# Two transformer blocks on one core: layers written out, first weights split first, norm sums a job later, feed-forward evictions as steps of their own

## The chip, the cores and the metric

The kernel runs on one core of one Trainium2 chip. The metric is the device time of one execution in microseconds; the median of a few runs is compared. The engines are named as in the profile: PE is TensorE, DVE is VectorE, ACT is ScalarE, POOL is GpSimd and SP is SyncE, which issues the DMAs of the weights.

## The reference

Everything is float32. There are 256 tokens of width 1024. The "first block" runs for two layers, then the "second block" for two layers.

```python
# first block, one layer
h = rms_norm(x, attn_norm) @ w_in              # queries, keys, values of three attentions
mix = [mla(h, 6 heads), diff_attention(h, 4 heads), gqa(h, 6 heads)]
x = x + mix @ w_o
gate, up = split(rms_norm(x, ffn_norm) @ w_gate_up)      # 2816 wide each
x = x + (silu(gate) * up) @ w_down
# second block, one layer
h = rms_norm(x) @ w_in                          # pool, conv, attention inputs, three gates
merged = g0 * pool(a) @ wa + g1 * (b_b * conv3(b_c * b_x)) @ wb + g2 * dilated_attention(q, k, v) @ wc
x = x + rms_norm(merged @ w_out)
x = x + rms_norm(memory_attention(rms_norm(x), rms_norm(mem)) @ w_mo)
ua, ub = split(rms_norm(x) @ w_up)              # 2816 wide each
x = x + rms_norm((silu(conv3(ua)) * ub) @ w_down)
```

## The kernel before, in words

**Weights.** All weight matrices are packed in HBM as chunks of 128 partitions by up to 1536 float32, 72 chunks for a layer of the first block and 104 for one of the second. SP loads them in order into a ring of five raw tiles (RAW). Each chunk is split in two: ACT copies it to weights_hi in a shorter format (`split_hi`, L607), and weights_lo is raw minus weights_hi, made by DVE (`split_lo`, L618) or, for the chunks in the plan's set `of_pool`, by POOL (`pool_lo`, L631). Four split slots exist (SPLIT), and the copy of chunk c waits until PE has used chunk c-4. Activations are split in the same way (x_hi, x_lo, hidden_hi, hidden_lo), and each product of a block is three matmuls: lo weights by hi input, hi weights by lo input, hi by hi (L705, L707, L708). A chunk of twelve 128x128 blocks feeds 36 matmuls.

**Jobs.** The work is a list of steps, `order_a` and `order_b`, that each engine walks in the same order, in its own instruction stream. The main step is a "job": a product of 256 output features, 48 matmuls for eight input blocks. Within a job's step ACT copies and DVE and POOL subtract all chunks up to two past the job's last one. An engine executes in order, so the place of an operation in the list decides what stands behind it.

**Norms at the start of a part.** The first job after a norm is written by `first_products` (L664, L667, and L673 for the lo input): it multiplies the unnormalised x (times gain). "front" makes x_hi (ACT, L855) and x_lo; "squares" makes the squares; POOL and DVE add them (`pool_norm`, `vector_adds`, L801 and L804), PE sums over partitions ("mean", L873), DVE makes the factor that is applied at the eviction. In the list "mean" stands after the second job and does the DVE additions as well, "factor" one job later. For the first layers' norms the copies of chunk 0 and 1 stand behind the first half of the fronts, chunk 0 and 1's lo parts are POOL's.

**Feed-forward.** There are eleven pairs of jobs, gate_i and up_i (first block) or ua_i and ub_i (second). Their PSUM tiles go round in a ring of three banks with all other jobs. One job late, DVE reads bank gate_i into merge_part (`vector_gate`, L1401), ACT takes tanh (L1389), DVE makes gated, scaled and hidden (L1408, L1411, L1414), ACT makes hidden_hi (L1394) and DVE hidden_lo (L1421). In the second block there is a convolution between: DVE L1944, ACT tap2 L1928, four DVE taps L1952, ACT tanh L1935, DVE L1959, L1962, L1965, ACT hidden_hi L1937, DVE hidden_lo L1972. Within a job's step, DVE does this before the job's `split_lo`; ACT does it after the job's `split_hi`:

```python
elif kind == "job":                                  # vector_b
    if name.startswith("ua") and name != "ua0":
        vector_up(dve, l, int(name[2:]) - 1)
    elif name.startswith("ub") and name != "ub0":
        vector_taps(dve, l, int(name[2:]) - 1)
    split_lo(pl, dve, l, pl.last_chunk(name) + 2)
```

The jobs down0 to down3 (132 matmuls each) follow, with `root_table` (an ACT table load, L742) ahead of them.

**Branches of the second block.** After q, k and v come a0 and a1 (input of the pool branch), bx01 to bc2 (of the convolution), and the gates gate0 to gate11, between which the dilated attention is done. DVE makes the pool windows (L2252 to L2268) and the convolution (L2276 to L2288) there. In this block POOL has only the chunks 0 and 1 and, in the products ma0 to mc3, every second chunk.

**Layers.** The two layers of a block are a hardware loop on every engine (`Fori`), with waits against registers. At the start of a layer DVE waits for all of x of the layer before, then copies the layer's gains to layer_gains (L1532 in the first block, L2111 in the second); ACT's first front waits for that copy.

Of the kernel before, what the change touches and what calls it, by code (L numbers as in the profile page):

```python
# [196 lines left out]
def first_jobs(stream):  # L197
# [11 lines left out]
    job("ckv", "w_in", "x", cols(C_KV, 2), full)  # L209
    job("kr", "w_in", "x", [[(C_KR - NOPE, MLA_QK)]], full)  # L210
    for name, first in (("dq0", C_DQ), ("dk0", C_DK), ("g0", C_GQ), ("g1", C_GQ + T), ("dq1", C_DQ + T), ("dk1", C_DK + T)):
        job(name, "w_in", "x", cols(first, 2), full)
# [125 lines left out]
class Signals:  # L338
# [4 lines left out]
    def __init__(self, ctx, nc, known, before=None, layers=1):  # L343
        self.ctx, self.nc, self.known, self.before, self.layers = ctx, nc, known or {}, before, layers
        self.sems = before.sems if before else {}
        self.marks, self.credit, self.last, self.writing = {}, {}, {}, None
# [6 lines left out]
    def mark(self, what, key=0):  # L353
        keys = self.marks.setdefault(what, [])
        assert key not in keys, (what, key)
        keys.append(key)
        self.last[self.writing] = what, key
        return self.sem(what), 1
# [4 lines left out]

    def previous(self, layer, what):

        return self.sem(what), layer * len(self.known.get(what, "?")) + self.start(what)
# [24 lines left out]
def transformer(nc, known, stream_a, jobs_a, stream_b, jobs_b, const_at,  # L391
                x_in, mem_in, pos_in, w_a, w_b, gains_a, gains_b, consts, out):
    ctx = ExitStack()
    with ctx:
# [64 lines left out]
        LA = place("layer_gains_a", na)  # L459
        LB = place("layer_gains_b", nb)  # L460
# [97 lines left out]
        mix_bank = [out_bank, turn_bank[1]]  # L558

# [10 lines left out]
        class Plan:  # L570
# [3 lines left out]
            def __init__(self, number, s, stream, jobs, uses, operands):  # L574
                self.number, self.s, self.stream, self.jobs = number, s, stream, jobs
                self.uses = {name: n for n, (name, _) in enumerate(uses)}
                self.freed = [f for _, f in uses]
                self.operands = operands


                self.of_pool = set()

            def bank(self, name):
                return bank[self.uses[name] % BANKS]
# [49 lines left out]
        def start_use(pl, pe, l, name):  # L634
            n = pl.uses[name]
            assert n == pl.next_use, (name, n, pl.next_use)
            pl.next_use += 1
            if n >= BANKS:
                pe.wait_ge(*pl.s.at(l, *pl.freed[n - BANKS]))
            return bank[n % BANKS]  # L640
# [205 lines left out]
        def scalar_front(pl, act, l, tag, i, gains, ready):  # L846

            s = pl.s
            if tag == "n1":
                act.wait_ge(*s.at(l, "gains"))  # L850
# [219 lines left out]
        def gain_a(name, k=0):  # L1070
            return LA[:, ga[name] + k:ga[name] + k + 1]
# [10 lines left out]
        order_a = [("front", ("n1", i)) for i in range(4)] + [("squares", "n1")]  # L1082
        order_a += [("job", "cq0"), ("job", "cq1"), ("mean", "n1"), ("job", "ckv"), ("factor", "n1"), ("job", "kr"), ("job", "dq0")]
# [44 lines left out]
        for kind, name in order_a:  # L1128
# [22 lines left out]
            "h": (HH, HL, lambda k: ("hidden_lo", k))})  # L1151
        plan_a.of_pool = {0, 1} | plan_a.chunk_range("dk0", "part2")
        for i in range(3):
            plan_a.uses[f"o{i}"] = plan_a.uses[f"part{i}"]
# [146 lines left out]
        def tensor_a(pe, l):  # L1301
            A.writing = "tensor"
# [3 lines left out]
            for kind, name in order_a:  # L1306
# [49 lines left out]
                elif kind == "pair_out":  # L1356
                    tensor_pair_out(pe, l, name)
                elif kind == "dif_sum":
# [65 lines left out]
        def scalar_a(act, l):  # L1424
            A.writing = "scalar"
            pl, s = plan_a, A
            pl.hi_next = 0
            for kind, name in order_a:
                if kind == "front":
# [5 lines left out]
                    elif i == 0:  # L1435
                        split_hi(pl, act, l, 0)
                elif kind == "squares":
                    split_hi(pl, act, l, 1)
# [13 lines left out]
                if kind == "job":  # L1452
# [35 lines left out]
                    elif name.startswith("gate") and name != "gate0":  # L1488
                        scalar_tanh(act, l, int(name[4:]) - 1)
                    elif name.startswith("up") and name != "up0":  # L1490
                        scalar_hidden(act, l, int(name[2:]) - 1)
                elif kind == "ffn_end":
                    scalar_tanh(act, l, name)
                    scalar_hidden(act, l, name)
                elif kind == "latent":
# [30 lines left out]
        def vector_a(dve, l):  # L1526
            A.writing = "vector"
# [5 lines left out]
            dve.wait_ge(*s.at(l, "gains"))  # L1533
            nc.vector.tensor_tensor(ROW[:, 40:42], LA[:, ga["diff_lq1"]:ga["diff_lq1"] + 2], LA[:, ga["diff_lk1"]:ga["diff_lk1"] + 2],
                                    ALU.mult).then_inc(*s.mark("lam_prod"))
            nc.vector.tensor_tensor(DOUT, gain_a("diff_out_gain"), gain_a("lambda_rest"), ALU.mult).then_inc(*s.mark("dout"))
            for g, (scaled, factor) in Q_GAINS.items():
                ins = nc.vector.tensor_scalar(scaled, gain_a(g), factor, None, ALU.mult)
            ins.then_inc(*s.mark("scaled_gains"))
            for kind, name in order_a:  # L1540
# [4 lines left out]
                if kind == "front":  # L1545
                    tag, i = name
                    vector_front(pl, dve, l, tag, i, lambda k: gain_a("attn_norm" if tag == "n1" else "ffn_norm", k))
                elif kind == "mean":
                    vector_adds(pl, dve, l, name)
# [3 lines left out]
                elif kind == "ffn_end":  # L1553
                    vector_gate(dve, l, name)
                    vector_hidden(dve, l, name)
                    vector_hidden_lo(dve, l, name)
                elif kind == "spread":
# [11 lines left out]
                elif kind == "job":  # L1569
                    if name.startswith("gate") and name != "gate0":  # L1570
                        vector_gate(dve, l, int(name[4:]) - 1)
                    elif name.startswith("up") and name != "up0":
                        vector_hidden(dve, l, int(name[2:]) - 1)
# [21 lines left out]
                    elif name.startswith("up") and name != "up0":  # L1595
                        vector_hidden_lo(dve, l, int(name[2:]) - 1)
# [67 lines left out]
        def gain_b(name, k=0, rows=P):  # L1664
            return LB[0:rows, gb[name] + k:gb[name] + k + 1]

        order_b = [("front", ("n1", i)) for i in range(4)] + [("squares", "n1")]
        order_b += [("job", "q0"), ("job", "k0"), ("mean", "n1"), ("job", "q1"), ("factor", "n1"), ("turn", "q0"), ("job", "k1"), ("turn", "k0"),
# [20 lines left out]
        order_b += [("front", ("n3", i)) for i in range(4)] + [("squares", "n3"), ("job", "ua0"), ("mean", "n3"), ("job", "ub0"), ("factor", "n3")]  # L1689
        for i in range(1, KF2 // 2):  # L1690
            order_b += [("job", f"ua{i}"), ("job", f"ub{i}")]
        order_b += [("ffn_end", KF2 // 2 - 1)]
# [757 lines left out]
```

## Time and profile before

| | us |
|---|---|
| median of three runs | 1921.43 (1918.64 to 1923.13) |
| the profiled execution, its own time | 1928.54 |
| its span | 1926.7 |
| granted TensorE clock, mean, of full speed | 0.958 |
| PE busy | 1782.0 (92%) |
| DVE, ACT, POOL busy | 1210.9 (63%), 904.3 (47%), 228.8 (12%) |

The profile is of one execution. The span is what its engines' first and last instruction enclose, 1.84 us less than the execution's own time. Busy time of PE includes matmuls that run at half clock. Idle time of an engine other than PE matters only where PE waits for it.

### The profile page before, as it was taken

Reading aid. Unit: us, or ns where it says so; the run is one execution under the profiler, and the core shown is the slowest. Engines: PE = TensorE matmul, PEld = TensorE weight load, DVE = VectorE, ACT = ScalarE, POOL = GpSimd, SP = SyncE. Lnnn points to the kernel's source line nnn. Section 1 sums busy time; section 2 is a strip of 40 time slices with the busy share of each in tenths; the row PEclk is TensorE's granted clock in tenths of the full one; section 3 lists DMA queues with packets and bytes.
Section 4 is the critical chain, followed back from the end, with each engine's and each line's share of the span. In section 5 each row is a group of like instructions: output and inputs, shape, how many; then the busy total and the mean of one; then the engine's idle time right before and its main releaser. Section 6 shows DMA issues by size and latency. Waiting matters only on the chain.

```text
span 1926.7 us, 35232 instructions
## 1 busy us (share of the span) xinstructions
PE 1782.0 (92%) x13736; PEld 1695.9 (88%) x13736; DVE 1210.9 (63%) x1654; ACT 904.3 (47%) x1275; POOL 228.8 (12%) x104
## 2 busy tenths in 40 slices
PE   6998999989998999989999888999799998879997
PEld 6876999989787999989899878999689898879997
DVE  4655577544665766366757757784567657758863
ACT  4454544434555444343443655544434445555542
POOL 3521200015411000010002200000200021010000
PEclk9988999989989999999999998999899999989999
DMA  6320455534212554554434433554344344424551
GB/s 235 118 66 28 158 193 181 185 112 157 94 44 72 197 183 154 181 181 147 138 130 164 153 121 132 166 196 149 135 161 163 105 152 162 153 97 160 195 173 50
DMA packets 52447, 276.60 MB, mean 144 GB/s; under 512 B 5936, under 2 KB 6320, under 8 KB 51888
## 3 DMA queue, kind: packets, MB, share of 16 engines
q1 hardware_dynamic: 51984, 272.14, 41.9%
q8 instruction: 114, 1.87, 0.4%
q10 hardware_dynamic: 288, 2.10, 0.3%
q14 instruction: 61, 0.50, 0.1%
HBM read 273.16 MB, written 1.05 MB: 142 GB/s over the span
## 4 chain that ended last, share of the span: by engine, by line
PE 68%; issue 17%; DVE 9%; ACT 5%; POOL 1%; DVEq 0%; ACTq 0%; POOLq 0%
PE bank L705 17%; PE bank L707 17%; PE bank L708 16%; DVE weights_lo L618 2%; PE scores L1212 2%; ACT weights_hi L607 2%; PE bank L1351 1%; PE bank L1348 1%; PE heads L1227 1%; PE heads L1803 1%; PE bank L714 1%; PE turned L1204 1%; PE bank L716 1%; PE bank L717 1%; PE bank L664 1%
## 5 line engine op out<-in xcount | busy, mean ns | idle before, releaser
L705 PE MATMUL bank<-x_hi,weights_lo 128*128 128x256 f32 (+1 forms) x2512 | 725.4, 289 | 13.4 <-DVE gates L2166 5.1
L707 PE MATMUL bank<-x_lo,weights_hi 128*128 128x256 f32 (+1 forms) x2512 | 715.9, 285 | 0.0
L708 PE MATMUL bank<-x_hi,weights_hi 128*128 128x256 f32 (+1 forms) x2512 | 715.4, 285 | 0.0
L618 DVE TENSOR_TENSOR weights_lo<-raw,weights_hi 128x1536 fp32r<-128x1536 f32 (+2 forms) x302 | 522.0, 1749 | 259.1 <-ACT weights_hi L607 258.6
L607 ACT ACTIVATE weights_hi<-raw 128x1536 fp32r<-128x1536 f32 (+3 forms) x352 | 501.0, 1442 | 259.3 <-PE bank L708 178.1
L705 PEld LDWEIGHTS bank<-x_hi,weights_lo 128*128 128x128 f32 (+1 forms) x2512 | 485.0, 193 | 23.4 <-issue 5.9
L707 PEld LDWEIGHTS bank<-x_lo,weights_hi 128*128 128x128 f32 (+1 forms) x2512 | 485.4, 193 | 2.1 <-issue 2.0
L708 PEld LDWEIGHTS bank<-x_hi,weights_hi 128*128 128x128 f32 (+1 forms) x2512 | 485.2, 193 | 0.0
L631 POOL TENSOR_TENSOR weights_lo<-raw,weights_hi 128x1536 fp32r<-128x1536 f32 (+4 forms) x50 | 165.3, 3316 | 1053.6 <-ACT weights_hi L607 1053.5
L705 PE MATMUL bank<-hidden_hi,weights_lo 128*128 128x256 f32 x704 | 198.0, 281 | 6.6 <-DVE weights_lo L618 5.1
L707 PE MATMUL bank<-hidden_lo,weights_hi 128*128 128x256 f32 x704 | 197.4, 280 | 0.0
L708 PE MATMUL bank<-hidden_hi,weights_hi 128*128 128x256 f32 x704 | 197.2, 280 | 0.0
L705 PEld LDWEIGHTS bank<-hidden_hi,weights_lo 128*128 128x128 f32 x704 | 133.0, 189 | 7.4 <-DVE weights_lo L618 5.5
L708 PEld LDWEIGHTS bank<-hidden_hi,weights_hi 128*128 128x128 f32 x704 | 132.8, 189 | 0.0
L707 PEld LDWEIGHTS bank<-hidden_lo,weights_hi 128*128 128x128 f32 x704 | 132.7, 188 | 0.0
L780 POOL TENSOR_TENSOR squares<-squares 128x512 f32<-128x512 f32 x28 | 41.4, 1478 | 557.8 <-ACT squares L1906 462.6
L664 PE MATMUL bank<-x_hi,weights_lo 128*128 128x256 f32 x160 | 55.3, 364 | 47.4 <-POOL weights_lo L631 40.3
L664 PEld LDWEIGHTS bank<-x_hi,weights_lo 128*128 128x128 f32 x160 | 40.9, 256 | 50.8 <-ACT x_hi L855 47.5
L1276 ACT ACTIVATE probs<-scores,row,head_factor 128x256 f32<-128x256 f32 x80 | 44.1, 561 | 49.8 <-DVE row L1244 49.8
L705 PE MATMUL bank<-mix_hi,weights_lo 128*128 128x256 f32 (+1 forms) x220 | 65.7, 299 | 0.0
L707 PE MATMUL bank<-mix_lo,weights_hi 128*128 128x256 f32 (+1 forms) x220 | 62.9, 286 | 0.0
L708 PE MATMUL bank<-mix_hi,weights_hi 128*128 128x256 f32 (+1 forms) x220 | 62.6, 285 | 0.0
(315 smaller groups left out, 2616.0 us busy)
## 6 DMA issues: line engine op xcount, KB each, us to landing
raw<-in_w_b SPq DMA_DIRECT2D x194, 768.0 KB, 4.7
raw<-in_w_a SPq DMA_DIRECT2D x122, 768.0 KB, 4.4
raw<-in_w_a SPq DMA_DIRECT2D x14, 512.0 KB, 3.6
raw<-in_w_b SPq DMA_DIRECT2D x10, 512.0 KB, 4.1
mem<-in_mem ACTq DMA_DIRECT2D x2, 1024.0 KB, 4.9
raw<-in_w_a SPq DMA_DIRECT2D x2, 752.0 KB, 4.1
raw<-in_w_b SPq DMA_DIRECT2D x2, 752.0 KB, 4.5
raw<-in_w_b SPq DMA_DIRECT2D x2, 720.0 KB, 5.1
```

The lines of the kernel that those rows point to most:

```text
L607: nc.scalar.activation(whi[c % SPLIT][:, 0:n], raw[c % RAW][:, 0:n], ACT.Copy).then_inc(*s.mark("weights_hi", c))
L618: nc.vector.tensor_tensor(wlo[c % SPLIT][:, 0:n], raw[c % RAW][:, 0:n], whi[c % SPLIT][:, 0:n].bitcast(F32), ALU.subtract).then_inc(*s.mar ...
L631: nc.gpsimd.tensor_tensor(wlo[c % SPLIT][:, 0:n], raw[c % RAW][:, 0:n], whi[c % SPLIT][:, 0:n].bitcast(F32), ALU.subtract).then_inc(*s.mar ...
L664: ins = nc.tensor.matmul(dst, wlo[c % SPLIT][0:rows, o:o + width], hi[0:rows, k, :], start=(n == 0), stop=False, skip_group_check=True)
L705: ins = nc.tensor.matmul(dst, wl, xh, start=start, stop=False, skip_group_check=skip)
L707: nc.tensor.matmul(dst, wh, xl, start=False, stop=False, skip_group_check=skip)
L708: ins = nc.tensor.matmul(dst, wh, xh, start=False, stop=stop, skip_group_check=skip)
L714: ins = nc.tensor.matmul(dst, xl, wh, start=first, stop=False, skip_group_check=True)
L716: nc.tensor.matmul(dst, xh, wl, start=False, stop=False, skip_group_check=True)
L780: nc.gpsimd.tensor_tensor(sq[:, 0:2, :], sq[:, 0:2, :], sq[:, 2 * n:2 * n + 2, :], ALU.add).then_inc(*s.mark("sq_pairs", (tag, n)))
L1212: ins = nc.tensor.matmul(score_bank[c][:, m * T:(m + 1) * T], q[:, m * P:(m + 1) * P], k, start=True, stop=True)
L1276: ins = nc.scalar.activation(PA[c][:, m, :], score_bank[c][:, m * T:(m + 1) * T], ACT.Exp, scale=f[:, m:m + 1], bias=ROW[:, r + m:r + m + ...
```

## The change

1. The layers are written out in Python: no `Fori`, waits on constants, gains read in place (the copies at L1532 and L2111 and the wait for all of x are gone; the small products of gains stand in "squares").
2. A new step "first_chunks" ahead of the fronts: ACT copies chunks 0 and 1 and POOL subtracts them; "squares" then copies two chunks more than before, ahead of the squares.
3. The sums of the norms: DVE's additions in a step "adds", PE's sum and the root in "mean" one job later, "factor" one job later again. In n1 of the second block only the additions move, to one job earlier. `pool_norm` stands at "adds". The job dq0 goes ahead of kr.
4. Feed-forward: the evictions are the steps "ffn_in" (gate or ua, tanh or tap2) and "ffn_out" (the rest), behind a job's step, so behind its `split_lo` on DVE. The tiles go round in six banks, with the two score banks and the heads bank. "ahead" splits one chunk more before the last ffn_out. `root_table` "down" stands behind down0.
5. The second block's `of_pool` gets the chunks of a0 to gate1, twelve chunks (12 to 23).

```diff
-    job("kr", "w_in", "x", [[(C_KR - NOPE, MLA_QK)]], full)
+    job("dq0", "w_in", "x", cols(C_DQ, 2), full)
+    job("kr", "w_in", "x", [[(C_KR - NOPE, MLA_QK)]], full)
...
+        ring = bank + score_bank + [out_bank]
+        ring_free = {}
...
+                oldest = list(range(BANKS + 3))
+                for name in self.names:
+                    n = next(n for n in oldest if n < BANKS or name.startswith(wide_ring))
+                    oldest.remove(n)
+                    oldest.append(n)
+                    self.at[name] = n
...
-        order_a = [("front", ("n1", i)) for i in range(4)] + [("squares", "n1")]
-        order_a += [("job", "cq0"), ("job", "cq1"), ("mean", "n1"), ("job", "ckv"), ("factor", "n1"), ("job", "kr"), ("job", "dq0")]
+        order_a = [("first_chunks", 0)] + [("front", ("n1", i)) for i in range(4)] + [("squares", "n1")]
+        order_a += [("job", "cq0"), ("job", "cq1"), ("adds", "n1"), ("job", "ckv"), ("mean", "n1"), ("job", "dq0"), ("factor", "n1"), ("job", "kr")]
...
-        order_a += [("front", ("n2", 3)), ("job", "gate0"), ("mean", "n2"), ("job", "up0"), ("factor", "n2")]
-        for i in range(1, KF // 2):
-            order_a += [("job", f"gate{i}"), ("job", f"up{i}")]
-        order_a += [("ffn_end", KF // 2 - 1)]
-        order_a += [("root_table", "down")] + [("job", f"down{i}") for i in range(4)]
+        order_a += [("front", ("n2", 3)), ("job", "gate0"), ("adds", "n2"), ("job", "up0"), ("mean", "n2"), ("job", "gate1"), ("factor", "n2"),
+                    ("ffn_in", 0), ("job", "up1"), ("ffn_out", 0)]
+        for i in range(2, KF // 2):
+            order_a += [("job", f"gate{i}"), ("ffn_in", i - 1), ("job", f"up{i}"), ("ffn_out", i - 1)]
+        order_a += [("ffn_in", KF // 2 - 1), ("ahead", f"up{KF // 2 - 1}"), ("ffn_out", KF // 2 - 1)]
+        order_a += [("job", "down0"), ("root_table", "down")] + [("job", f"down{i}") for i in range(1, 4)]
...
+                elif kind == "first_chunks":
+                    split_hi(pl, act, l, 1)
                 elif kind == "squares":
-                    split_hi(pl, act, l, 1)
+                    split_hi(pl, act, l, 3)
...
-            dve.wait_ge(*s.previous(l, "x_new"))
-
-            nc.vector.tensor_copy(LA[:, :], GA[:, bass.ds(l, 1), :].rearrange("p a n -> p (a n)")).then_inc(*s.mark("gains"))
...
+        order_b += [("front", ("n3", i)) for i in range(4)] + [("squares", "n3"),
+                    ("job", "ua0"), ("adds", "n3"), ("job", "ub0"), ("mean", "n3"), ("job", "ua1"), ("factor", "n3"),
+                    ("ffn_in", 0), ("job", "ub1"), ("ffn_out", 0)]
+        for i in range(2, KF2 // 2):
+            order_b += [("job", f"ua{i}"), ("ffn_in", i - 1), ("job", f"ub{i}"), ("ffn_out", i - 1)]
...
-        plan_b.of_pool = {0, 1}
+        plan_b.of_pool = {0, 1} | plan_b.chunk_range("a0", "gate1")
...
-                elif kind == "ffn_end":
+                elif kind == "ffn_in":
                     vector_up(dve, l, name)
+                elif kind == "ffn_out":
                     vector_taps(dve, l, name)
                     vector_hidden2_lo(dve, l, name)
...
-                    if name.startswith("ua") and name != "ua0":
-                        vector_up(dve, l, int(name[2:]) - 1)
-                    elif name.startswith("ub") and name != "ub0":
-                        vector_taps(dve, l, int(name[2:]) - 1)
                     split_lo(pl, dve, l, pl.last_chunk(name) + 2)
...
-            with dve.Fori(0, DEPTH) as l:
+            for l in range(DEPTH):
                 vector_a(dve, l)
```

## Rows read from the trace of the kernel before

**Rows 1.** The page, busy time and share of the span of TensorE:
```profile
PE 1782.0 (92%) x13736; PEld 1695.9 (88%) x13736; DVE 1210.9 (63%) x1654; ACT 904.3 (47%) x1275; POOL 228.8 (12%) x104
```

**Rows 2.** Waits of TensorE: total us, times, longest:
```profile
PE bank L664 <- POOL weights_lo L631: 40.3, 4, 15.1
PE turned L873 <- DVE squares L804: 13.9, 6, 4.0
...
PE bank L705 <- DVE gates L2166: 5.1, 2, 2.5
```

**Rows 3.** Waits of TensorE again, window 0 to 700 alone:
```profile
PE turned L873 <- DVE squares L804: 6.4, 4, 1.8
```

**Rows 4.** Timeline of TensorE: start, us, instructions, idle before:
```profile
424.53 0.57 PE L664 MATMUL bank<-x_hi,weights_lo 128*128 128x256 f32 x1 [7.91 <-POOL weights_lo L631]
...
828.75 0.58 PE L664 MATMUL bank<-x_hi,weights_lo 128*128 128x256 f32 x1 [5.64 <-POOL weights_lo L631]
...
1160.70 0.58 PE L664 MATMUL bank<-x_hi,weights_lo 128*128 128x256 f32 x1 [2.52 <-ACT x_hi L855]
...
1167.57 2.08 PE L673 MATMUL bank<-x_lo,weights_hi 128*128 128x256 f32 x16
...
1308.78 0.38 PE L705 MATMUL bank<-hidden_hi,weights_lo 128*128 128x256 f32 x1 [2.55 <-DVE weights_lo L618]
...
1379.48 0.57 PE L664 MATMUL bank<-x_hi,weights_lo 128*128 128x256 f32 x1 [11.65 <-POOL weights_lo L631]
```

**Rows 5.** Windows: length, busy (instructions) of each engine, granted clock, DMA:
```profile
29.90:33.30 3.40, 3.40 (x18) 3.40 (x18) 0.00 (x0) 0.62 (x1) 2.70 (x1) 0.50 0.65 229
944.70:951.50 6.80, 5.78 (x27) 5.79 (x28) 4.31 (x8) 4.45 (x10) 0.00 (x0) 0.50 0.33 116
1190.00:1300.00 110.00, 110.00 (x920) 110.00 (x919) 89.53 (x123) 54.70 (x63) 0.00 (x0) 1.00 0.54 180
```

**Rows 6.** Chain that ended last, end of two first jobs: start, us:
```profile
21.18 1.93 PE bank L673 x16
...
430.69 1.93 PE bank L673 x16
```

**Rows 7.** Timeline of VectorE between the first two layers:
```profile
419.81 0.18 DVE L1532 COPY layer_gains_a<-gains_a 128x34 f32 x1 [2.46 <-issue]
```

**Rows 8.** Timeline of VectorE, one gate pair of the second block:
```profile
1283.77 3.42 DVE L618 TENSOR_TENSOR weights_lo<-raw,weights_hi 128x1536 fp32r<-128x1536 f32 x2
...
1287.78 0.68 DVE L1944 TENSOR_TENSOR merge_part<-bank,y 128x512 f32<-128x512 f32 x1
...
1290.05 1.78 DVE L1952 SCALAR_TENSOR_TENSOR conv<-merge_part,layer_gains_b,conv 128x255 f32<-128x255 f32 x4
1292.53 0.69 DVE L1959 SCALAR_TENSOR_TENSOR t<-tanh,conv 128x512 f32<-128x512 f32 x1 [0.70 <-ACT tanh L1935]
```

**Rows 9.** Timeline of ScalarE, the same pair:
```profile
1288.50 0.91 ACT L1928 ACTIVATE conv<-merge_part,layer_gains_b 128x256 f32<-128x256 f32 x2 [2.59 <-DVE merge_part L1944]
1289.31 1.47 ACT L607 ACTIVATE weights_hi<-raw 128x1536 fp32r<-128x1536 f32 x1
1291.86 0.63 ACT L1935 ACTIVATE tanh<-conv 128x512 f32<-128x512 f32 x1 [1.08 <-DVE conv L1952]
1294.78 0.63 ACT L1937 ACTIVATE hidden_hi<-t 128x512 fp32r<-128x512 f32 x1 [2.29 <-DVE t L1965]
```

**Rows 10.** Timeline of GpSimd, first block, three low parts in a row:
```profile
71.99 11.32 POOL L631 TENSOR_TENSOR weights_lo<-raw,weights_hi 128x1536 fp32r<-128x1536 f32 x3 [2.64 <-ACT weights_hi L607]
```

**Rows 11.** Timeline of VectorE, first block beside them, and second block's branches:
```profile
72.21 3.85 DVE L1625 TENSOR_TENSOR qk<-qk,t 128x512 f32<-128x512 f32 x1
...
901.16 1.22 DVE L2252 TENSOR_TENSOR pool_in<-pool_in,y 96x1024 f32<-96x1024 f32 x1 [2.44 <-ACT pool_in L2029]
...
907.08 1.22 DVE L2268 TENSOR_TENSOR pool_in<-pool_mean,pool_in 96x1024 f32<-96x1024 f32 x1
...
933.36 0.96 DVE L2288 TENSOR_TENSOR conv_z<-conv_sum,conv_b 128x768 f32<-128x768 f32 x1
```

More of the change, by code:

```diff
@@ L354, in mark @@
         keys = self.marks.setdefault(what, [])
-        assert key not in keys, (what, key)
-        keys.append(key)
+        assert (key not in keys) == (self.layer == 0), (what, key)
+        if self.layer == 0:
+            keys.append(key)
         self.last[self.writing] = what, key
@@ L1301, in tensor_a @@
         def tensor_a(pe, l):
+            A.layer = l
             A.writing = "tensor"
@@ L1357, in tensor_a @@
                     tensor_pair_out(pe, l, name)
+                    if name == PAIRS + 2:
+                        for c in range(2):
+                            ring_free[BANKS + c] = s.at(l, "pair_exp", 2 * PAIRS - 2 + c)
+                        ring_free[BANKS + 2] = s.at(l, "mix_lo", PAIRS - 1)
                 elif kind == "dif_sum":
@@ L1664, in gain_b @@
         def gain_b(name, k=0, rows=P):
-            return LB[0:rows, gb[name] + k:gb[name] + k + 1]
-        order_b = [("front", ("n1", i)) for i in range(4)] + [("squares", "n1")]
-        order_b += [("job", "q0"), ("job", "k0"), ("mean", "n1"), ("job", "q1"), ("factor", "n1"), ("turn", "q0"), ("job", "k1"), ("turn", "k0"),
+            return GB[0:rows, B.layer, gb[name] + k:gb[name] + k + 1]
+        order_b = [("first_chunks", 0)] + [("front", ("n1", i)) for i in range(4)] + [("squares", "n1")]
+        order_b += [("job", "q0"), ("adds", "n1"), ("job", "k0"), ("mean", "n1"), ("job", "q1"), ("factor", "n1"), ("turn", "q0"), ("job", "k1"), ("turn", "k0"),
                     ("job", "q2"), ("turn", "q1"), ("job", "k2"), ("turn", "k1"), ("job", "v0"), ("turn", "q2"), ("job", "v1"), ("turn", "k2"),
@@ L1688, in transformer @@
         order_b += [("root_table", "mo")] + [("job", f"mo{i}") for i in range(4)] + [("norm", "p2"), ("spread", "p2")]
[L1689 to L1692, printed above, removed]
-        order_b += [("root_table", "down")] + [("job", f"down{i}") for i in range(4)] + [("norm", "p3"), ("spread", "p3")]
+        order_b += [("front", ("n3", i)) for i in range(4)] + [("squares", "n3"),
[3 more added lines that the diff above has]
+            order_b += [("job", f"ua{i}"), ("ffn_in", i - 1), ("job", f"ub{i}"), ("ffn_out", i - 1)]
+        order_b += [("ffn_in", KF2 // 2 - 1), ("ahead", f"ub{KF2 // 2 - 1}"), ("ffn_out", KF2 // 2 - 1)]
+        order_b += [("job", "down0"), ("root_table", "down")] + [("job", f"down{i}") for i in range(1, 4)] + [("norm", "p3"), ("spread", "p3")]
         QK_B = [j for i in range(3) for j in (f"q{i}", f"k{i}")]
@@ L2358, in pool_layer @@
         def pool_layer(pl, pool, l, order):
-            pl.s.writing = "pool"
+            pl.s.layer, pl.s.writing = l, "pool"
             pl.pool_next = 0
             for kind, name in order:
-                if kind == "mean" or kind == "squares" and ("mean", name) not in order or kind == "norm" and ("squares", name) not in order:
+                if kind == "first_chunks":
+                    pool_lo(pl, pool, l, 1)
+                if (kind, name) in (("adds", "n1"), ("adds", "n3")) or pl.number == 0 and (kind, name) == ("adds", "n2") \
+                        or kind == "squares" and ("adds", name) in order and name in ("mem", "n2") or kind == "norm" and ("adds", name) not in order:
                     pool_norm(pl, pool, l, name)
@@ L2368, in _ @@
         def _(pool):
-            with pool.Fori(0, DEPTH) as l:
+            for l in range(DEPTH):
                 pool_layer(plan_a, pool, l, order_a)
-            with pool.Fori(0, DEPTH) as l:
+            for l in range(DEPTH):
                 pool_layer(plan_b, pool, l, order_b)
@@ L2382, in _ @@
                 dve.wait_ge(loaded[n], 16)
-            with dve.Fori(0, DEPTH) as l:
+            for l in range(DEPTH):
                 vector_a(dve, l)
@@ L2387, in _ @@
             dve.wait_ge(*O.at(0, "sines"))
-            with dve.Fori(0, DEPTH) as l:
+            for l in range(DEPTH):
                 vector_b(dve, l)
@@ L2396, in _ @@
                 act.wait_ge(loaded[n], 16)
-            with act.Fori(0, DEPTH) as l:
+            for l in range(DEPTH):
                 scalar_a(act, l)
@@ L2402, in _ @@
             load_root_table("second")
-            with act.Fori(0, DEPTH) as l:
+            act.wait_ge(loaded["gains_b"], 16)
+            for l in range(DEPTH):
                 scalar_b(act, l)
```

113 lines of the change are left out of this document (53 added, 60 removed).

## The prediction

> **What bounds the kernel now.** I read the page first, then PE's waits, its timeline at the places they name, windows of PE at half clock, and DVE and ACT in the feed-forward. The page shows PE busy 1782.0 of 1926.7 us [rows 1]: a change can gain only from PE's idle time or from slow matmuls. The longest waits stand ahead of the first job of each layer (40.3 us in four) [rows 2]. The feed-forward is the other side: in a window of 110 us PE never stops, at full clock, 920 matmuls or 0.1196 us each, while DVE is busy for 89.5 us of it [rows 5]. A pair of jobs is 96 matmuls, 11.48 us, and 2.667 chunks (a chunk is 36 matmuls, 4.30 us). PE has no idle time to give there, and what is added to DVE's and ACT's turn can cost.
>
> **1. Layer starts.** PE's last matmul before the second layer is at 424.53 - 7.91 = 416.62 us [rows 4]. DVE then sits for 2.46 us that are nothing but issue, at the loop's end, before it copies the gains [rows 7]; both go. The first job needs x_hi, whose first three quarters no longer wait for it, and two split chunks, which ACT and POOL now do ahead of the fronts. So PE can go on at once, at full clock: 48 matmuls are 5.8 us, and with 0.2 of hand-over the job ends at 422.6. Before, it ended at 430.69 + 1.93 = 432.62 [rows 6], and 0.57 us idle followed (the missing copies of later chunks, also moved): -10.6. At 828.75 PE had been idle for 5.64, from 823.11 [rows 4]; the same working ends that job at 829.0, where it needed 8.1 us (as 424.53 to 432.62) and another half microsecond: -8.4. The second block's second layer comes after a norm. The nearest row is n3, where the chunks were split in time: idle 2.52, first product 1160.70, last 1167.57 + 2.08 = 1169.65, so 9.0 us at mostly half clock [rows 4]. PE was free at 1379.48 - 11.65 = 1367.83; it starts at 1370.3 and ends at 1379.3, against 1379.48 + 8.4 = 1387.9: -8.6. At the very start the splits depend on the first DMA, as before; the first job ends some 1.9 us earlier (x_hi no longer stands between them on ACT; it ended at 21.18 + 1.93 [rows 6]), and 0.7 of waiting for the next lo part goes: -2.6. Removing register waits I cost at nothing: they are no part of these stalls.
>
> The Trainium skill, "Runtime: NRT & Kernel Launch", section "Instruction fetch mechanics", says that a taken branch breaks sequential prefetch, so that kernels prefer unrolling. The 2.46 us of issue at the loop's end agree with it; the sum uses the row alone.
>
> **2. Sums of the norms.** PE waits 6.4 us in four for DVE's squares in the first block [rows 3]. One job of 5.7 us later all four are ready: -6.4. After such stalls PE runs at half clock: 29.90 to 33.30, 3.40 us, busy throughout, granted 0.50, that is 1.2 of 2.4 GHz [rows 5], costs 1.7. It goes at the first two layers' starts: -3.4. What becomes late next is the factor, one job later too; the eviction of cq0 then comes after dq0, and three banks just hold that.
>
> Parts 1 and 2: -10.6 - 8.4 - 8.6 - 2.6 - 6.4 - 3.4 = **-40.0**.
>
> **3. Feed-forward of the second block.** This is where I expect the loss. In the new order each engine's turn is: split, ffn_in, split, ffn_out, and each waits for the other. ACT's copy H precedes DVE's subtraction L; DVE's read of ua (L1944) stands behind L; ACT's tap2 waits for it; ACT's next H stands behind tap2; DVE's L waits for that H; the taps stand behind L; then tanh, DVE's three operations, ACT's hidden_hi, and only behind that the next H. Nothing in the loop overlaps. Before, DVE evicted ahead of L, while ACT made H.
> - ffn_in: L1944 to tap2 0.72 (1287.78 to 1288.50), tap2 to H 0.81 [rows 8, 9]: 1.53.
> - ffn_out: taps to tanh 1.81 (1290.05 to 1291.86), tanh to L1959 0.67, to hidden_hi 2.25 (1292.53 to 1294.78), hidden_hi to H 0.54 (0.63 less the overlap of 0.1 that tap2's 0.91 shows) [rows 8, 9]: 5.27.
> - a split: H 1.47 and L; two L in a row take 3.42, so 1.7 each [rows 8, 9]: 3.17 for a first chunk, 1.67 for each further one.
>
> A pair is 1.53 + 5.27 + 2 x 3.17 + 0.667 x 1.67 = 14.25 us, against PE's 11.48. Six banks don't help: PE waits for weights, not for banks. For the whole: 11 x 1.53 + 11 x 5.27 + 20 splits x 3.17 + 6 further chunks x 1.67 + 0.5 for hidden_lo = 148.7 us. It begins when ub1 has just started, some 1182.8 (1169.65, two jobs of 5.74, hand-overs), so the last hidden_lo is there at 1331.5. down0 can by then have done 11 of its 22 blocks; it needs the 21st and on, so PE passes at 1332.9 the matmul that it now does at 1308.78 [rows 4]: +24.1. That contains the loss of the stall that stands at 1308.78 (2.55). In both layers PE also waits for n3's sum, 7.5 us together (the 13.9 of L873 in all [rows 2] less the first block's 6.4 [rows 3]). In a chain that sets the pace that wait only moves, but it lets DVE start the chain up to 1.6 sooner against PE; I take that off once: the second layer is +22.5. Together **+46.6**. Lower bound: the chain is hidden after all, and the 7.5, the 2.55 twice and four stretches of half clock at 1.7 go: -19.
>
> **4. Feed-forward of the first block.** The same chain is shorter: in 0.71 + 0.54 = 1.25, out 2.24 + 0.54 = 2.78 (like kinds of operation), 11.48 us a pair, just PE's own. 11 x 1.25 + 11 x 2.78 + 20 x 3.17 + 6 x 1.67 + 0.5 = 118.2 from 0.9 after up1's start, where PE comes to hidden block 20 after 115.9: some 3.2 us with the hop, twice: **+6.5**. Bounds 0 and, if each pair slips by 0.5, +13.
>
> **5. POOL's share of the branches.** Twelve chunks at 3.5 us (11.32 for three, less the 0.69 of the one DVE operation between them [rows 10, 11]). DVE is relieved of 12 x 1.7 = 20 us, but DVE and POOL get in each other's way: a DVE operation that takes 0.69 alone took 3.85 while POOL subtracted [rows 11], so it waits for the running chunk. The pool windows now stand there: from 901.16 to 907.08 + 1.22 = 908.3, 14 operations, about nine of them with two inputs in SBUF [rows 11]. POOL gets a chunk every 4.3 us of PE's time, and DVE one or two operations between two of them, seven chunks: the last operation ends near 932.6. The convolution, done at 933.36 + 0.96 = 934.3 before, then follows to 941, gate1's eviction to 951, where PE waited until 945.7. PE waits there already, 2.5 us per layer [rows 2], and runs 6.8 us at half clock behind it, 5.78 of them busy [rows 5]. I take +5 to +6 a layer: **+12**. If nothing collides, the 2.5 goes and the clock with it: -4.5 a layer, -9; if each of the nine waits for a whole chunk, +20.
>
> The Trainium skill, "SBUF — State Buffer", section "Who interferes with whom", has the rule behind it: a DVE instruction with two SBUF inputs contends with a GpSimd instruction that reads SBUF, and the loser blocks fully. The trace agrees (0.69 against 3.85). It does not say who is next when both wait; that choice lies in my +12.
>
> **Sum.** -40.0 + 46.6 + 6.5 + 12 = +25.1 on the profiled 1928.54. The median of the runs is 7.1 lower; the difference of the two kernels stays: 1921.4 + 25 = **1946**.
>
> **The rivals.**
> - *The evictions keep up (the other side).* If ACT gets ahead in splitting so that H and L overlap, the pair's cycle is at most 11.48, and six banks take the delay. Decides: cycle of a pair above or below 11.48. For it: DVE has 20 us in 110 idle. Against it: the code's order, in which ACT cannot pass tap2 and hidden_hi. Part 3 is then -19, part 4 nothing: -40 - 19 + 12 = -47, 1875. Chance 0.24.
> - *POOL's share pays.* Parts 3 and 4 as forecast, part 5 -9: 1925. For it: POOL is busy 12%. Chance 0.10.
> - *Stalls bring half clock.* 2.77 us idle per pair; one of 2.5 us brought half clock for 6.8 us [rows 2, 5]. If each costs 1.7 us or more that the chain doesn't hide, 20 pairs are +30: 1976. Chance 0.10.
> - Forecast: 0.52, its own range 1930 to 1962. Other: 0.04.
>
> **How the numbers follow.** The likeliest is 1946. The range of 1876 to 1970 takes in the first rival's time on one side and most of the third on the other. Less than 0.2% (3.8 us) is about what a measurement can't tell from no change. Faster: the first rival, a quarter of the second and the other cases, 0.29; same: 0.05; slower: 0.66.
>
> **What would show it.** Right: PE's first product of the second layer at 0.3 us idle or less, and no issue gap on DVE there; L873 without waits in the first block; in the feed-forward of the second block PE 80% busy, waiting for weights_lo L618, ACT idle behind hidden ("t"), 14 us from one L1944 to the next; DVE's L2252 to L2268 spread over 20 us or more. Wrong: PE 100% busy in the feed-forward, or DVE's operations at their old length beside POOL.

## The result and the profile after

The changed kernel takes 1966.2 us (median of four, 1964.17 to 1971.84) where the kernel before takes 1922.3 in the same runs: ratio 1.0236, 95% interval 1.021 to 1.0262, so 2.4% slower. The forecast was 1946, with a range of 1876 to 1970. The profiled execution took 1964.17 us with a span of 1962.4, 35.6 more than that of before at nearly the same mean clock (0.957).

The page's busy times, against [rows 1]:

```profile
PE 1789.9 (91%) x13736; PEld 1703.6 (87%) x13736; DVE 1206.8 (61%) x1626; ACT 901.7 (46%) x1275; POOL 333.9 (17%) x128
```

The number of matmuls is the same; PE is busy for 8 us more and idle for 28 us more. What PE waits for has changed (total us, times, longest), against [rows 2, 3]:

```profile
PE bank L709 <- DVE hidden_lo L1984: 26.3, 4, 9.8
PE bank L709 <- DVE weights_lo L621: 20.4, 10, 3.9
PE bank L668 <- POOL weights_lo L634: 14.7, 1, 14.7
...
PE bank L709 <- DVE hidden_lo L1430: 7.1, 2, 3.7
...
PE bank L668 <- DVE y L2112: 6.3, 1, 6.3
...
PE bank L709 <- DVE gates L2174: 2.8, 2, 1.5
...
PE turned L876 <- DVE squares L808: 2.1, 2, 1.4
```

The waits for POOL ahead of three layers are gone (40.3 us in four has become 14.7 in one), and so are most of those for the norms' sums (13.9 us has become 2.1). The two lines on top belong mostly to the feed-forward of the second block. Both were small in the kernel before:

```profile
PE bank L705 <- DVE weights_lo L618: 7.5, 6, 2.6
...
PE bank L705 <- DVE hidden_lo L1972: 1.5, 2, 0.8
```

PE in windows of this feed-forward (columns as in [rows 5]):

```profile
1190.00:1290.00 100.00, 88.18 (x681) 86.21 (x681) 68.25 (x89) 41.33 (x47) 0.00 (x0) 0.95 0.43 145
1300.00:1320.00 20.00, 6.70 (x49) 6.08 (x48) 13.12 (x21) 6.95 (x9) 0.00 (x0) 0.76 0.30 106
```

In [rows 5] 110 us held 920 matmuls; here 100 us hold 681, and then PE stands for two thirds of 20 us. DVE is less busy than before (68 of 100 us, was 89.5 of 110) and no engine is full: the sign of a chain through several engines. DVE's timeline of one pair:

```profile
1240.20 0.69 DVE L1956 TENSOR_TENSOR merge_part<-bank,y 128x512 f32<-128x512 f32 x1
1243.24 3.43 DVE L621 TENSOR_TENSOR weights_lo<-raw,weights_hi 128x1536 fp32r<-128x1536 f32 x2 [2.35 <-ACT weights_hi L610]
1246.58 1.79 DVE L1964 SCALAR_TENSOR_TENSOR conv<-merge_part,gains_b,conv 128x255 f32<-128x255 f32 x4
1249.07 0.69 DVE L1971 SCALAR_TENSOR_TENSOR t<-tanh,conv 128x512 f32<-128x512 f32 x1 [0.70 <-ACT tanh L1947]
...
1251.99 0.76 DVE L1984 TENSOR_TENSOR hidden_lo<-t,hidden_hi 128x256 fp32r<-128x256 f32 x2 [0.70 <-ACT hidden_hi L1949]
1253.36 1.76 DVE L621 TENSOR_TENSOR weights_lo<-raw,weights_hi 128x1536 fp32r<-128x1536 f32 x1 [0.61 <-ACT weights_hi L610]
1255.04 0.69 DVE L1956 TENSOR_TENSOR merge_part<-scores,y 128x512 f32<-128x512 f32 x1
...
1283.04 0.68 DVE L1956 TENSOR_TENSOR merge_part<-bank,y 128x512 f32<-128x512 f32 x1
```

and ACT's:

```profile
1240.92 0.91 ACT L1940 ACTIVATE conv<-merge_part,gains_b 128x256 f32<-128x256 f32 x2 [2.43 <-DVE merge_part L1956]
1241.73 2.85 ACT L610 ACTIVATE weights_hi<-raw 128x1536 fp32r<-128x1536 f32 x2
1248.40 0.63 ACT L1947 ACTIVATE tanh<-conv 128x512 f32<-128x512 f32 x1 [3.82 <-DVE conv L1964]
1251.32 0.63 ACT L1949 ACTIVATE hidden_hi<-t 128x512 fp32r<-128x512 f32 x1 [2.29 <-DVE t L1977]
1251.86 1.47 ACT L610 ACTIVATE weights_hi<-raw 128x1536 fp32r<-128x1536 f32 x1
```

Read the two together: whenever one engine works, the other's next row ends its wait. DVE idles 2.35 us for weights_hi, ACT 2.43 for merge_part, 3.82 for the taps, 2.29 for hidden. No copy of ACT (L610) in these rows waits for PE to free a split slot. In the kernel before some did, which means that ACT was ahead of PE there:

```profile
1279.60 1.49 ACT L607 ACTIVATE weights_hi<-raw 128x1536 fp32r<-128x1536 f32 x1 [2.95 <-PE bank L705]
```

From the L1956 at 1240.20 to the one three pairs later at 1283.04 are 42.84 us, 14.28 a pair.

By stages, worked out from PE's timelines as the distance between the first matmuls of the same products (profiled executions, in us; the first stage begins with the span, the last ends with PE's last matmul):

| stage | before | after | difference |
|---|---|---|---|
| first block, first layer, up to its mix | 108.7 | 105.6 | -3.1 |
| gate0 to the next layer's first matmul, both layers | 398.2 | 393.3 | -4.9 |
| second layer of the first block, up to mix | 93.7 | 94.0 | +0.2 |
| attention of the first block, both | 228.1 | 226.1 | -2.0 |
| second block, up to ua0, both layers | 664.0 | 663.5 | -0.5 |
| ua0 to the next layer or PE's last matmul, both | 426.0 | 471.9 | **+45.9** |
| sum | 1918.7 | 1954.3 | +35.6 |

### The profile page after: what moved, and what is told of

Read it like the earlier page. It is cut to its first block, busy times and chain, and to the rows that moved or that the text cites. A ratio compares the mean times of both kernels' runs of the same rounds, so it can differ in the third digit from the quotient of the medians.

```text
span 1962.4 us, 31983 instructions
## 1 busy us (share of the span) xinstructions
PE 1789.9 (91%) x13736; PEld 1703.6 (87%) x13736; DVE 1206.8 (61%) x1626; ACT 901.7 (46%) x1275; POOL 333.9 (17%) x128
## 4 chain that ended last, share of the span: by engine, by line
PE 64%; DVE 20%; ACT 10%; issue 6%; DMA 0%; POOL 0%; SPq 0%; DVEq 0%; ACTq 0%
PE bank L709 13%; PE bank L712 13%; PE bank L711 13%; DVE weights_lo L621 6%; ACT weights_hi L610 6%; DVE conv L1964 2%; PE scores L1216 2%; PE bank L1356 1%; PE scores L711 1%; PE scores L709 1%; PE scores L712 1%; PE turned L1208 1%; PE bank L718 1%; PE bank L1353 1%; PE heads L1810 1%
## 5 line engine op out<-in xcount | busy, mean ns | idle before, releaser
L621 DVE TENSOR_TENSOR weights_lo<-raw,weights_hi 128x1536 fp32r<-128x1536 f32 (+1 forms) x278 | 481.5, 1754 | 288.8 <-ACT weights_hi L610 288.4
L709 PE MATMUL bank<-x_hi,weights_lo 128*128 128x256 f32 (+1 forms) x1808 | 527.8, 292 | 28.3 <-DVE weights_lo L621 20.1
L610 ACT ACTIVATE weights_hi<-raw 128x1536 fp32r<-128x1536 f32 (+3 forms) x352 | 497.8, 1438 | 114.5 <-PE bank L712 74.6
L711 PE MATMUL bank<-x_lo,weights_hi 128*128 128x256 f32 (+1 forms) x1808 | 517.8, 286 | 0.0
L712 PE MATMUL bank<-x_hi,weights_hi 128*128 128x256 f32 (+1 forms) x1808 | 517.5, 286 | 0.0
L709 PEld LDWEIGHTS bank<-x_hi,weights_lo 128*128 128x128 f32 (+1 forms) x1808 | 350.9, 194 | 39.7 <-DVE weights_lo L621 17.4
L711 PEld LDWEIGHTS bank<-x_lo,weights_hi 128*128 128x128 f32 (+1 forms) x1808 | 351.3, 194 | 2.2 <-issue 2.0
L712 PEld LDWEIGHTS bank<-x_hi,weights_hi 128*128 128x128 f32 (+1 forms) x1808 | 351.2, 194 | 0.0
L709 PE MATMUL scores<-x_hi,weights_lo 128*128 128x256 f32 x448 | 127.5, 285 | 2.9 <-DVE weights_lo L621 2.6
L711 PE MATMUL scores<-x_lo,weights_hi 128*128 128x256 f32 x448 | 127.0, 284 | 0.0
L712 PE MATMUL scores<-x_hi,weights_hi 128*128 128x256 f32 x448 | 126.9, 283 | 0.0
```

The lines of the kernel that those rows point to most:

```text
L610: nc.scalar.activation(whi[c % SPLIT][:, 0:n], raw[c % RAW][:, 0:n], ACT.Copy).then_inc(*s.mark("weights_hi", c))
L621: nc.vector.tensor_tensor(wlo[c % SPLIT][:, 0:n], raw[c % RAW][:, 0:n], whi[c % SPLIT][:, 0:n].bitcast(F32), ALU.subtract).then_inc(*s.mar ...
L709: ins = nc.tensor.matmul(dst, wl, xh, start=start, stop=False, skip_group_check=skip)
L711: nc.tensor.matmul(dst, wh, xl, start=False, stop=False, skip_group_check=skip)
L712: ins = nc.tensor.matmul(dst, wh, xh, start=False, stop=stop, skip_group_check=skip)
```

## The experiments

Each kernel was timed beside the kernel before (1923 to 1925 us in these runs). "The changed kernel" is the one above, 1966.2.

**1. The second block's order put back.** DVE reads ua and does the taps ahead of a job's weights_lo again; ACT's order, the six banks and all else stay.

```diff
                 elif kind == "ffn_in":
-                    vector_up(dve, l, name)
+                    if name in (0, KF2 // 2 - 1):
+                        vector_up(dve, l, name)
...
                 elif kind == "job":
+                    if name.startswith("ua") and name not in ("ua0", "ua1"):
+                        vector_up(dve, l, int(name[2:]) - 1)
+                    elif name.startswith("ub") and name != "ub0":
+                        vector_taps(dve, l, int(name[2:]) - 1)
                     split_lo(pl, dve, l, pl.last_chunk(name) + 2)
```

> The changed kernel with one thing put back: in the second block's feed-forward DVE evicts (L1944's read, the taps) ahead of a job's weights_lo, as before the change. Theory (the serial turn H, L, read, tap2, H, L, taps, tanh, hidden, hidden_hi sets the pace): the feed-forward of each layer goes from 232.8 back to about 207 us, so -51: 1915 us, faster than before the change (1922). PE busy without a stop between ua1 and down0. Rival (the debt comes from the sums and the factor of n3 being a job later, or from the six banks): the stalls stay, the time is within 10 us of 1966.

Measured 1902.0 us, ratio 0.9867 (0.9839 to 0.9895): 64 less than the changed kernel and faster than before. ua0 to the layer's end takes 208.6 and 202.6 us, not 239.3 and 232.6: -60.7. PE in the same window as above:

```profile
1190.00:1290.00 100.00, 99.66 (x832) 99.45 (x830) 83.03 (x113) 49.94 (x58) 0.00 (x0) 1.00 0.53 182
```

The order is the cause. The rival falls: the later sums and the six banks are still there. The gain is more than the 51 expected: these two stages are 14.8 us shorter than in the kernel before (411.2 against 426.0), where PE still waited 7.5 us for n3's sum and 5.4 us longer at the second layer's start.

**2. Both orders put back.** As 1, and the same for gate and up.

> As the one before, and the first block's feed-forward too has DVE's evictions ahead of weights_lo. Theory: PE's waits for hidden_lo in down0 of the first block (3.7 and 3.4 us) and the 3.1 us of half clock behind them go: -7 to -10 beside the kernel with only the second block's order put back, about 1907 us. Rival (the first block's chain of 11.48 us a pair has room, and the 3.7 us come from ffn_out standing last): no difference beyond 3 us.

1888.0 us, ratio 0.982 (0.9802 to 0.9838), 14 less than kernel 1. gate0 to the next layer's first matmul takes 191.0 and 191.1 us, together 11.3 less than in the changed kernel (393.3) and 11.6 less than in kernel 1. Of the 11.3, 7.1 are the waits for hidden_lo (3.7 and 3.4) and 4.2 are time in which the same matmuls kept PE busy, behind them, at half clock. This is more than the 7 to 10 expected.

**3. The second block's chunks 12 to 23 back on DVE** (`plan_b.of_pool = {0, 1}`), nothing else.

> The changed kernel with the second block's chunks 12 to 23 back on DVE. The prediction's part 5 (DVE and POOL block each other, +5 to +6 us a layer): -12, 1954 us. What the stages of the two traces say (a0 to gates: -1.9 us in the first of the two layers, +2.5 in the second): no difference beyond 3 us, 1966. POOL's share pays: slower by 5 or more.

1957.7 us, ratio 1.0185 (1.0145 to 1.0225), 8.5 less than the changed kernel, but its four runs are two of 1949 to 1950 and two of 1965. The two profiled executions differ by 15.1 us, and 12.1 of them lie ahead of the second block, where the kernels are the same. In the stage that the edit touches, from a0's matmuls to out0's, the difference is 1.0 us in the one layer and 3.5 in the other. The two numbers in the expectation, -1.9 and +2.5, were counted from the layer's start, which another part of the change had made 2.9 us shorter in the first of the layers. Counted behind it, up to the wait for the gates, the changed kernel takes 1.1 and 3.5 us more than the kernel before. What the share does is plain in DVE's timeline of the changed kernel, where GpSimd subtracts beside it:

```profile
888.40 1.22 DVE L2258 TENSOR_TENSOR pool_in<-pool_in,y 96x1024 f32<-96x1024 f32 x1 [8.60 <-ACT pool_in L2042]
889.66 1.22 DVE L2265 TENSOR_TENSOR pool_window<-pool_in 96x1024 f32<-96x1024 f32 x1
890.91 3.37 DVE L2270 TENSOR_TENSOR pool_mean<-pool_window,const_b 96x16 f32<-96x16 f32 x1
...
894.40 4.27 DVE L2265 TENSOR_TENSOR pool_window<-pool_window 96x768 f32<-96x768 f32 x1
...
907.37 4.42 DVE L2274 TENSOR_TENSOR pool_in<-pool_mean,pool_in 96x1024 f32<-96x1024 f32 x1
...
924.60 0.96 DVE L2294 TENSOR_TENSOR conv_z<-conv_sum,conv_b 128x768 f32<-128x768 f32 x1
```

Two rows of kernel 3, without the share:

```profile
876.27 1.22 DVE L2258 TENSOR_TENSOR pool_in<-pool_in,y 96x1024 f32<-96x1024 f32 x1 [2.52 <-ACT pool_in L2042]
...
878.78 0.17 DVE L2270 TENSOR_TENSOR pool_mean<-pool_window,const_b 96x16 f32<-96x16 f32 x1
```

An operation on 16 columns takes 3.37 us, and without the share it takes 0.17. The windows take 23.4 us (888.40 to 911.79) instead of 7.1 [rows 11]. The first row's idle time, 8.60 against 2.52, shows that DVE is relieved of its chunks but gains nothing there: it waits for ACT, and the windows begin 63.6 us after the layer's second job in both kernels.

**4. Three banks.** The changed kernel with the feed-forward's tiles in the three banks of all jobs.

> The changed kernel with the feed-forward's tiles in the three banks that all jobs use, not six. Theory (PE waits for split weights, never for a bank): within 5 us of 1966. Rival (evictions come so late now that the three more banks are what holds them): slower by 20 us or more.

1965.0 us, ratio 1.0207 (1.019 to 1.0224): no difference. PE's waits, though, read otherwise, and my wording "never for a bank" was wrong:

```profile
PE bank L709 <- DVE t L1977: 39.1, 16, 3.1
```

With three banks PE stops for a bank (DVE's read of ub, L1977), with six a little later for weights: one chain, met at two places.

**5. Both orders and DVE's chunks put back** (kernel 2 with the edit of 3).

> The changed kernel with DVE's evictions ahead of weights_lo in both feed-forwards (1888 us) and, besides, the second block's chunks 12 to 23 back on DVE. If the share costs by itself what it cost beside the late evictions (8.5 us on the median): 1880. If that difference was only the half clock in other stages: 1888. Either way over 30 us faster than the kernel before the change.

1881.0 us (1879.1 to 1893.4), ratio 0.9795 (0.9772 to 0.9817), the fastest median: 2.1% less than before. Against kernel 2 the share costs 7 by the medians, whose intervals overlap, and 2.8 and 3.3 us in the stage that it touches.

**6. Both orders put back, three banks.**

> The changed kernel with DVE's evictions ahead of weights_lo in both feed-forwards, and three banks instead of six. Theory (banks are never waited for, since DVE reads a tile within one job): within 3 us of 1888. Rival (part of the 37 us gained on the kernel before comes from the three more banks): slower by 5 us or more, with waits of PE for gated or up in the feed-forward.

1903.8 us, ratio 0.9906 (0.9882 to 0.993): 16 slower than kernel 2. The rival holds. The added waits are at the first pair only, for example here in the second block:

```profile
1163.26 0.38 PE L709 MATMUL bank<-x_hi,weights_lo 128*128 128x256 f32 x1 [1.24 <-DVE merge_part L1962]
```

The factor is a job later now, so gate0's and ua0's first read is too, and its bank is wanted meanwhile. Between the two profiled executions, 14.3 us apart, PE is idle for 6.5 us more and the same matmuls keep it busy for 7.8 more. Of the 14.3, 7.7 lie in the four feed-forwards. The rest lies mostly in the first block's other stages, in none of which PE idles more than 1 us longer; there it is the granted clock that differs. So some 8 of the 16 us are shown to be the banks'.

**7. The late order alone, in the kernel before.** The four evicting calls moved behind `split_lo` in `vector_a` and `vector_b`; loops, three banks and early sums as they were.

```diff
...
                 elif kind == "job":
+                    split_lo(pl, dve, l, pl.last_chunk(name) + 2)
                     if name.startswith("ua") and name != "ua0":
                         vector_up(dve, l, int(name[2:]) - 1)
                     elif name.startswith("ub") and name != "ub0":
                         vector_taps(dve, l, int(name[2:]) - 1)
-                    split_lo(pl, dve, l, pl.last_chunk(name) + 2)
```

> The kernel before the change with one thing changed: DVE evicts gate, up, ua and ub behind the job's weights_lo. Theory (the serial turn alone makes the loss, whatever the banks, sums and layers): the two feed-forwards of the second block lose 55 to 61 us, those of the first 7 to 14: 1984 to 1997 us. Rival (late eviction costs that much only together with the factor that is now a job later): +20 or less, 1945.

1977.9 us, ratio 1.0302 (1.0277 to 1.0326), +55. The second block's feed-forward takes 246.7 and 235.9 us where it took 218.8 and 207.2 (+56.6). The first block's lost only 4 us, less than the 7 to 14 expected. So the order alone is enough, and nearly all of the loss is in the block with the convolution.

**8. Sums back where they were**, in kernel 5.

> The first of these kernels (orders put back, no share) with the sums of the norms (additions, mean, factor) back where the kernel before has them. Prediction's part 2: PE waits again 1.3 to 1.8 us in the first block and 3.5 to 4 us in n3, about 12 us together with some half clock: +12 to +16. Rival (the mean's wait only moves): within 3 us.

1915.8 us (ten runs), ratio 0.9973 (0.9961 to 0.9986): 35 slower than kernel 5, over twice what was expected. PE's waits:

```profile
PE turned L876 <- DVE squares L808: 20.5, 8, 4.0
```

These are 20.5 us in eight waits, where the kernel before has 13.9 in six [rows 2] and kernel 5 has 1.7 in two. With chunks split first, PE comes to the sum sooner and the squares come later on ACT: PE waits 2.9 and 4.0 us at the first two layers instead of 1.3 and 1.4. The waits are 18.8 us more than in kernel 5. The rest of the 35 no single wait shows.

**9. No first_chunks**, in kernel 5: the first chunks are split behind the first half of the fronts, as before, at n3 too.

> The kernel of 1881 us (DVE's orders put back, no share) without the step first_chunks: the first chunks are split where the kernel before does it, behind the first half of the fronts, and squares copies no further ahead. If the early splits are the gain at the layers' starts (7.6, 5.3 and 4.8 us of PE's idle time gone, 3.6 of half clock): slower by some 20. If the written-out layers are (no loop end of 2.5 us, no copy of the gains): 5 us or less.

1899.7 us, ratio 0.9868 (0.9838 to 0.9899): 19 slower than kernel 5. PE's wait for POOL's first chunks is 29.0 us in five waits (15.3 in one in kernel 5).

**10. Layers written out, in the kernel before**, waits on constants, all else as it was.

> The kernel before the change with its layers written out and waits on constants; the copies of the gains and DVE's wait for x of the layer before stay (that wait is left out for the first layer of each block). If the loop's end (2.46 us of issue on DVE) is part of PE's wait at each later layer: 2 to 3 us less idle at each of the two loop boundaries, some -6 with clock: 1917. If instead chunk 0's low part alone decides there: no difference, 1922.

1920.9 us (ten runs, 1909 to 1930), ratio 0.9968 (0.9943 to 0.9992), -4 by the medians. PE's waits at the three later starts are 5.31, 5.28 and 9.56 us, where they were 7.91, 5.64 and 11.65: 2.6 and 2.1 less at the two loop ends, 0.4 less between the blocks, where no loop goes round.

**11. Chunks 5 and 6 of the first block on DVE**, in kernel 5.

> The kernel of 1881 us with chunks 5 and 6 of the first block on DVE, not POOL. PE's last wait for a norm's sum (1.44 us at the start of the second layer) stands behind a DVE addition of 3.59 us that POOL's chunk holds up. If that is the cause: the addition takes 0.4, the wait goes, and the half clock behind it: -3 to -6. Rival (the squares themselves come too late): no difference within 2 us.

1886.7 us, ratio 0.9808 (0.9779 to 0.9837): not faster. The mechanism is there: the addition takes 0.43 us, where kernel 5 has 3.59, and PE's sum (L876) waits for it no more.

```profile
421.01 0.43 DVE L808 TENSOR_TENSOR squares<-squares 128x256 f32<-128x256 f32 x1
```

But the stage is 2.9 us longer. PE idles 1.4 us less there, and the same matmuls keep it busy for 4.3 us more, at a mean clock of 0.94 of full speed instead of 1.00. No run shows why.

**12. The bank of p3's factor**, in kernel 5: `("ua", "ub", "p3_factor")` as the names of the wide ring.

> The kernel of 1881 us with the spread factor of the last norm of the second block (p3) in one of the six banks, so that q0 of the next layer doesn't get its bank. In that kernel PE waits 6.28 us for DVE's last read of that bank (L2118), although the first two tiles of x_hi are there 2.5 us before. If the bank holds the job: the wait falls to about 3.5 us, named x_hi, at one layer start: -2 to -3 in the stage, -1 to -3 on the median. If x_hi's later tiles hold it anyway: the first matmul is earlier, the job's end is not: no difference.

1883.7 us, ratio 0.9803 (0.9775 to 0.9831). From the factor's matmuls to the first job's end 14.3 us, and 14.4 in kernel 5: no difference. PE's one wait of 6.28 us has become one of 3.58 and then one of 1.48, both for x_hi. The bank did hold the first matmul, but x_hi's later tiles hold the job.

## Why the prediction was right, point by point

**Direction, mechanism and place** came from part 3, and there the working holds to a per cent: 14.25 us a pair worked out, 14.28 measured. That rules out the first rival, whose pair is at most 11.48. The chain with what stands ahead of it was to take 22.1 + 148.7 = 170.8 us from ua0's first matmul to the 21st block of down0; it took 171.5 (1147.71 to 1319.24 us):

```profile
1319.24 0.58 PE L709 MATMUL bank<-hidden_hi,weights_lo 128*128 128x256 f32 x1 [9.81 <-DVE hidden_lo L1984]
```

Kernels 1 and 7 show the cause from both sides. From ua0 on, without the wait at the second layer's start, the loss is 25.9 and 25.4 us, against +24.1 and +22.5. Six banks don't help there, as I said (kernel 4 is as slow with three). That PE waits only for weights was wrong: in down0 it waits for hidden_lo, and with three banks for a bank. The rival of the half clock is partly there: the clock in the two windows shown is 0.95 and 0.76 of full speed. But the matmuls that it slows stand in time in which the chain keeps PE waiting anyway, so the chain takes 171.5 us and not more.

**Part 4**, +6.5: 11.3 against kernel 2. The waits of 3.7 and 3.4 us are the 3.2 of the sum; I left out the half clock behind them, 4.2 us together. In the kernel before the same order costs 4 us (kernel 7).

**Part 5**, +12: 4.5 and 6.1 us in the stages that it touches (both layers together, by kernels 3 and 5), 8.5 and 7 by the medians. The collision is as read from [rows 11]: a DVE operation that meets a running chunk takes 3.2 to 3.3 us more. The size was off. The windows ended 23.4 us after their start, not 31, since only five of their operations met a running chunk. And of these 16.3 us only 4.0 are left at the convolution's last operation (100.75 us after the layer's second job, 96.76 in kernel 3), because the chunks that DVE split between the windows and the convolution are GpSimd's now. My sum had 6.7 there.

**Part 1**, -30.2 of its own: from PE's last matmul of the layer before to the second job, the second layer took 16.6 us and takes 6.1 (-10.5, forecast -10.6), the second block's first 14.3 and 6.2 (-8.1, forecast -8.4). The second block's second layer went from 20.3 to 14.4: -5.9, forecast -8.6. The step that failed there is taking n3 as its like. At p3 DVE's adds of x stand beside POOL's early chunks and take 1.65 and 2.23 us, where they take 0.68 at n3. So ACT's x_hi comes 1.0 us later for the first two tiles and 2.5 for the others, counted from the norm's factor (kernel 12 rules out the bank). The same collision as in part 5 was left out here. The very start gave 0.9 of 2.6.

**Part 2**, -9.8. In the changed kernel itself it gave about half: the waits in the first block fell from 6.4 to 2.1 us. Of the half clock, PE's busy time shows 1.4 us less ahead of the first mix, and 0.8 more at the second layer. What stayed at the second layer is a wait of 1.4 us behind a DVE addition that GpSimd's chunk holds up (kernel 11). Yet without the part kernel 5 is 35 us slower (kernel 8). The term was taken from the kernel before, where chunks were late and covered the sums. When part 1 takes that stall away, the sum of squares is next, and the later "mean" keeps what part 1 wins. I had asked what is late next for the factor, not for the squares. Taken out of kernel 5 or 2 one at a time, the other pieces are worth 19 us (the first chunks) and 16 (six banks, some 8 of them shown); the loops are worth 4 in the kernel before. These sizes don't add up to the 42 between the kernel before and kernel 5, which fits pieces that need each other.

**The sum.** +25 was forecast. +44 was measured on the medians and +36 between the two profiled executions, since that of before lies 6 us above its median and that of after 2 below. Against the forecast the profiles are 10.5 us slower: parts 1, 2, 3 and 4 came out some 5 us worse each, and part 5 came out 6 to 7.5 better. So the total is closer than its terms, in part by luck. The direction and the place are not luck, but 1966 lies above the 1962 at which my forecast's own range ended, and near the edge of the whole range.

**The better kernel** is the change without its new order on DVE and without POOL's share: 1881 us, 2.1% below the kernel before and 4.3% below the changed one. Kernels 11 and 12 did not improve on it.

## What to carry to other kernels

When two in-order engines hand tiles to each other, write down one turn of the loop with every "stands behind" beside every "waits for". If each hand-over goes the other way than the one before, the turn's time is the sum of both engines' work, however idle each of them is (here 14.25 us worked out, 14.28 measured), and more buffers only move the place where it shows (kernel 4). And size a stall's removal together with whatever becomes late next: the sums were forecast at 10 us from the old kernel's rows and were worth 35 in the new one. And where two engines slow each other, look for every place where they now run side by side: here the pool windows were foreseen, and the additions at p3 and of the squares were not.

## What the runs showed of the hardware that was not expected

The attention stage of the first block's first layer, the same instructions in the same order, took 115.6 us in the kernel before and 106.2 in kernel 7, which changes nothing ahead of it or in it. Idle time is no less in the faster one; the difference is in the granted clock (columns as in [rows 5], before and then kernel 7):

```profile
108.72:224.30 115.58, 105.87 (x693) 89.33 (x691) 62.10 (x137) 60.81 (x135) 22.85 (x10) 0.85 0.21 69
```
```profile
108.74:214.90 106.16, 94.97 (x692) 82.05 (x691) 66.49 (x137) 60.80 (x135) 23.02 (x10) 0.95 0.22 75
```

A stage full of short waits can differ by 9 us between executions in this way, so kernels some 5 us apart (5, 11 and 12) aren't ordered by these runs.
